# A macaron encoder layer on eight cores: the first load's queue and order, norm sums partly on GpSimd, and moved steps in the mixing stage

**Trace summary.** The page is one execution under the profiler, slowest core; times in us unless marked ns, Lnnn a source line. Parts: engine busy times, 40 slices in busy tenths (PEclk is TensorE's granted clock), DMA queues, the critical chain, the costliest instruction groups (busy, mean ns, idle before and its releaser), DMA issues.

```text
span 1450.6 us, 23849 instructions; the slowest of 8 cores (1445.1 to 1450.6 us)
## 1 busy us (share of the span) xinstructions
PE 1419.3 (98%) x8189; PEld 777.2 (54%) x8189; DVE 608.4 (42%) x1159; ACT 391.4 (27%) x640; POOL 139.3 (10%) x214
## 2 busy tenths in 40 slices
PE   5999999999999999998999999999999999999999
PEld 2555555555555455555666555555555555555554
DVE  3436226223422485565555344563252251253235
ACT  5620110111011356556554222442101101101110
POOL 2010000000000045561000000000000000000000
PEclk9999999999999999999999999999999999999999
DMA  9743410321011341226434812224404204200014
GB/s 227 173 66 49 72 31 15 51 52 30 1 30 30 93 191 27 25 31 106 67 67 59 247 30 44 66 47 78 79 2 73 45 1 73 45 1 1 1 37 203
DMA packets 61172, 93.04 MB, mean 64 GB/s; under 512 B 42912, under 2 KB 44512, under 8 KB 59776
## 3 DMA queue, kind: packets, MB, share of 16 engines
q0 software_dynamic: 17936, 57.32, 22.4%
q1 hardware_dynamic: 43120, 34.20, 8.0%
HBM read 114.97 MB, written 18.38 MB: 92 GB/s over the span
## 4 chain that ended last, share of the span: by engine, by line
PE 89%; DMA 3%; SPq 2%; issue 2%; DVE 2%; POOL 1%; ACT 1%; DVEq 0%; POOLq 0%; ACTq 0%
PE ps L505 44%; PE ps L566 22%; PE ps L1085 4%; PE ps L1090 4%; PE ps L1106 4%; PE ps L1010 2%; PE ps L836 2%; DMA qT<-yt 2%; PE ps L448 1%; PE ps L771 1%; PE ps L1023 1%; PE ps L923 1%; PE ps L966 1%; SPq L700 1%; DMA X<-xin 1%
## 5 line engine op out<-in xcount | busy, mean ns | idle before, releaser
L505 PE MATMUL ps<-hT,ring 128*128 128x448 bf16 (+1 forms) x3520 | 651.1, 348 | 4.2 <-DVE hT L462 3.9
L505 PEld LDWEIGHTS ps<-hT,ring 128*128 128x128 bf16 x3520 | 344.5, 98 | 308.8 <-issue 7.8
L519 DVE TENSOR_TENSOR Abuf<-ps,sl 128x448 bf16<-128x448 f32 (+1 forms) x220 | 134.0, 611 | 481.1 <-PE ps L505 463.8
L566 PE MATMUL ps<-Abuf,Wo 128*128 128x448 bf16 (+1 forms) x1760 | 330.9, 347 | 0.0
L518 ACT ACTIVATE sl<-ps 128x448 bf16<-128x448 f32 (+1 forms) x220 | 116.7, 533 | 727.1 <-PE ps L505 720.2
L566 PEld LDWEIGHTS ps<-Abuf,Wo 128*128 128x128 bf16 x1760 | 172.2, 98 | 151.1
L570 DVE SCALAR_TENSOR_TENSOR X<-ps,X 128x448 f32<-128x448 f32 (+1 forms) x320 | 195.5, 611 | 114.9 <-PE ps L566 113.4
L394 POOL DMA_DIRECT2D ring<-wst x71 | 38.2, 539 | 903.6 <-PE ps L505 608.3
L462 DVE SCALAR_TENSOR_TENSOR hT<-X,colv,rstd 128x448 bf16<-128x448 f32 (+1 forms) x120 | 76.6, 669 | 37.9 <-ACT rstd L459 37.9
L1010 PE MATMUL ps<-hT,ring 128*128 128x448 bf16 (+1 forms) x320 | 63.7, 342 | 0.1
L1085 PE MATMUL ps<-hT,ring 128*128 128x448 bf16 (+1 forms) x320 | 63.6, 342 | 0.0
(11 more groups left out here) (104 smaller groups left out, 803.4 us busy)
## 6 DMA issues: line engine op xcount, KB each, us to landing
ring<-wst POOLq DMA_DIRECT2D x63, 512.0 KB, 6.3
Wo<-wo POOLq DMA_DIRECT2D x12, 768.0 KB, 9.9
xsp<-X SPq DMA_DIRECT2D x5, 1792.0 KB, 6.1
X<-xsp SPq DMA_DIRECT2D x5, 1792.0 KB, 17.6
X<-xin POOLq DMA_DIRECT2D x8, 896.0 KB, 29.9
y_out<-X SPq DMA_DIRECT2D x6, 896.0 KB, 3.6
ring<-wst POOLq DMA_DIRECT2D x8, 384.0 KB, 10.0
Wo<-wo POOLq DMA_DIRECT2D x4, 512.0 KB, 5.6
```

Of the source, the lines that this page charges most:

```text
L505: P.pe(lambda: T.matmul(ps[:, bks[x][half], 0:n], lhsT=w[:, kc, 128 * half:128 * half + 128], rhs=hT[:, kc, c0s[g]:c0s[g] + n], start=(kc ...
L519: P.dve(lambda: V.tensor_tensor(out=Abuf[:, jj, c0s[g]:c0s[g] + n], in0=ps[:, bu, 0:n], in1=slt[i][:, 0:n], op=ALU.mult), r=[bank[bu], r_s ...
L566: P.pe(lambda: T.matmul(ps[:, bk, 0:n], lhsT=Wo[b][:, jj, 128 * m:128 * m + 128], rhs=Abuf[:, jj, c0s[g]:c0s[g] + n], start=(jj == 0), sto ...
```

**Timings so far.**

| | before |
|---|---|
| median of 3 runs | 1452.57 us (lowest 1451.29) |
| profiled execution | 1451.66 us, span of its slowest core 1450.6 us |
| spans of the eight cores | 1445.1 to 1450.6 us |
| PE / DVE / ACT / POOL busy | 98% / 42% / 27% / 10% |
| granted TensorE clock | 1.00 on every core |
| chain that ended last | PE 89%, DMA 3%, SP queue 2%, issue 2%, DVE 2%, POOL 1%, ACT 1% |

**Reference program.**

```python
def half_swiglu(x, g, w_in, w_out):
    h = rmsnorm(x, g)                        # x * rsqrt(mean(x*x) + eps) * g
    gate, up = jnp.split(h @ w_in, 2, axis=-1)
    return x + 0.5 * ((jax.nn.silu(gate) * up) @ w_out)

x = half_swiglu(x, norm_ffn1, ffn1_w_in, ffn1_w_out)            # D_MODEL 1024, D_FF 2816
h = rmsnorm(x, norm_mix)
u, q, k, v, ga, gb = jnp.split(h @ w_in, SPLITS, axis=-1)
q, k = rmsnorm(q, q_norm), rmsnorm(k, k_norm)                   # 16 query heads, 2 kv heads, head dim 64
ya = multiscale_pool(u, ...)                                    # windows 2, 4, 8, 16
yb = swa(q, k, v, sinks)                                        # 64-query blocks, 192 keys
x = x + (sigmoid(ga + b0) * (ya @ w_pool_proj) + sigmoid(gb + b1) * (yb @ w_attn_proj)) @ w_out
x = half_swiglu(x, norm_ffn2, ffn2_w_in, ffn2_w_out)
```

**Patch.** The four loads of the first group of X go out from SyncE (`x0`), and every ring load carries a dependence on the first of them. In the first pass the first two gate blocks of group 0 run as one interleaved pair, the third and fourth follow, and group 1 comes after that; groups 3 and 4 are fed two groups ahead. For `n3`, and for groups 3 and 4 of `n1`, GpSimd adds the squares of blocks 0 to 6, and TensorE sums over partitions with two matmuls (the accumulated tile and block 7) instead of eight. The last group of `n2` gets its own `rstd` tile. In the mixing stage one `hT` write is let go at a step instead of two, `u` of group 0 is taken in another order, the attention output has three tiles instead of two, two output stores leave from GpSimd, the resources of the cached keys and values are split in halves, and some last steps of the pooling branch are moved. The last block of the output is computed and stored in two halves, the two before it singly. SyncE has 24 semaphores for its transfers instead of 12.

```diff
-    P = Prog(nc)
+    P = Prog(nc, {"sp": 24, "pool": 12})
...
-            P.dma("pool", lambda: nc.gpsimd.dma_start(out=ring[...], in_=wst[i, :, 0:w_]), w=[r_ring[sl_]])
+            P.dma("pool", lambda: nc.gpsimd.dma_start(out=ring[...], in_=wst[i, :, 0:w_]), w=[r_ring[sl_]], extra=x0[0:1])
...
-    load_x(0, 2)
+    x0 = [P.dma("sp", lambda a=a: nc.sync.dma_start(out=X[0][:, a:a + 2, :], in_=xin[:, 0, a:a + 2, :]), w=rX[0][a:a + 2])
+          for a in range(0, KC, 2)]
...
-        lagq.append(mm)
+        if key != "n3" and not (key == "n1" and g >= 3):
+            lagq.append(mm)
+            return
+        if key == "n3":
+            ac, rac = accL, r_sl[0:2]
+            ab, rab = (accB, r_accB) if g % 2 == 0 else (accM, r_sl[2])
+        else:
+            ac, rac = accX, r_sq[0:2]
+            ab, rab = sqt[2 + g % 2], r_sq[2 + g % 2]
+        if kc == 0:
+            sqp[g] = (t, rt)
+        elif kc < KC - 1:
+            src, rsrc = (sqp[g][0], [sqp[g][1]]) if kc == 1 else (ac, rac)
+            dst, rdst = (ab, [rab]) if kc == KC - 2 else (ac, rac)
+            P.gps(lambda: G.tensor_tensor(out=dst[:, 0:n], in0=src[:, 0:n], in1=t[:, 0:n], op=ALU.add), ...)
+        else:
+            def mm2():
+                P.pe(lambda: T.matmul(ps[:, sbk, 0:n], lhsT=cb[:, 0, :], rhs=ab[:, 0:n], start=True, stop=False), ...)
+                P.pe(lambda: T.matmul(ps[:, sbk, 0:n], lhsT=cb[:, 0, :], rhs=t[:, 0:n], start=False, stop=True), ...)
+                norm_fin(key, g, lo, n, gcol, sbk)
+            lagq.append(mm2)
...
+        if key == "n2" and g == NG - 1:
+            rs, rrs = rst2, r_rst2
...
         def first_pass1():
             feed(0)
             tick(0)
             drain(8)
-            gate_multi([(0, 0)], 0, True)
+            post = gate_multi([(0, 0), (1, 1)], 0, post=False)
             feed(1)
-            post = gate_multi([(1, 1)], 0, post=False)
             tick(0)
-            drain(8)
+            drain(3)
             post()
+            drain(3)
             gate_multi([(2, 2)], 0)
-            feed(2)
-            gate_multi([(0, 0), (1, 1)], 1)
-            gate_multi([(2, 2)], 1)
+            drain(2)
             gate_multi([(3, 3)], 0)
-            tick(0)
-            drain(8)
-            gate_multi([(3, 3)], 1)
-            for g in range(2, NG):
-                if g + 1 < NG:
-                    feed(g + 1)
+            for g in range(1, NG):
+                if g == 1:
+                    feed(2)
+                if 3 <= g + 2 < NG:
+                    ahead.append(g + 2)
                 gate_multi([(0, 0), (1, 1)], g)
                 tick(0)
                 drain(4)
                 gate_multi([(2, 2)], g)
+                while ahead:
+                    feed(ahead.pop())
                 drain(8)
                 gate_multi([(3, 3)], g)
...
+                end = last and store and g == NG - 1 and m == KC - 1
+                for (a, z) in ([(0, n // 2), (n // 2, n)] if end else [(0, n)]):
...
-                    step = 2 if g == NG - 1 else 4
+                    step = 4 if g < NG - 1 else 2 if m < 6 else 1
...
     def next_step():
-        drain(2)
+        drain(1)
...
-        k = ucnt["y"] % 2
+        k = ucnt["y"] % 3
...
             drain(1)
+            tick(0)
             norm_sq("n3", g, m, lo_, n, C_G3)
-            tick(2)
```

More of the change, by code:

```diff
@@ L48, with __init__ @@
 class Prog:
-    def __init__(self, nc, ndma=12):
+    def __init__(self, nc, ndma):
         self.nc = nc
@@ L55, in __init__ @@
         self.ccount = {e: 0 for e in self.csem}
-        self.dpool = {q: [[nc.alloc_semaphore("d_%s%d" % (q, i)), 0] for i in range(ndma)] for q in ("sp", "pool")}
+        self.dpool = {q: [[nc.alloc_semaphore("d_%s%d" % (q, i)), 0] for i in range(ndma[q])] for q in ("sp", "pool")}
         self.dnext = {"sp": 0, "pool": 0}
@@ L94, in add @@
         if dma:
-            slot = self.dpool[eng][self.dnext[eng] % self.ndma]
+            slot = self.dpool[eng][self.dnext[eng] % self.ndma[eng]]
             self.dnext[eng] += 1
@@ L229, in build @@
         rst.append(t)
+    cur += 128
     m0 = cur
@@ L236, in build @@
         PT.append(t)
+    yt3, e = at("yt3", [128, 4, 128], BF16, e)
     assert e <= m0
@@ L277, in build @@
         vtm.append(t)
+    rst2, e = at("rst2", [128, GW], F32, e)
+    mend = m0 + 8 * TM * 2 + 4 * KC * GW * 2
+    accB, e = at("accB", [128, GW], BF16, mend)
+    e = scr + NSQ * 2 * GW
+    accL, e = at("accL", [128, GW], F32, e)
+    accM, e = at("accM", [128, GW], BF16, e)
+    accX, e = at("accX", [128, GW], F32, scr)
     e = x_off
@@ L320, in build @@
     r_sq = [R("sq%d" % i) for i in range(NSQ)]
+    r_rst2 = R("rst2")
     r_sqx = [R("sqx%d" % i) for i in range(8)]
     r_sl = [R("sl%d" % i) for i in range(3)]
+    r_accB = R("accB")
     r_rst = [R("rst%d" % i) for i in range(2)]
@@ L339, in build @@
     r_PT = [R("PT0"), R("PT1")]
-    al_mT = [rX[NG - 1], r_ub[1], r_ub[1] + r_SS, r_SS + r_ub[0], r_ub[0] + r_ktm + r_vtm]
-    al_tg, al_yt = r_sq[0:2], r_sq[2:4]
+    al_mT = [rX[NG - 1], r_ub[1], r_ub[1] + r_SS, r_SS + r_ub[0], r_ub[0] + r_ktm + r_vtm + [r_rst2]]
+    al_tg = r_sq[0:2]
     al_PT = [[r_sq[3]] + r_sl, [r_sl[2]] + r_rst]
     r_tg, r_hb = R("tg"), R("hbg")
-    yts, r_yts = [yt, yt2], [R("yt"), R("yt2")]
+    yts, r_yts = [yt, yt2, yt3], [R("yt"), R("yt2"), R("yt3")]
+    al_y = [r_sq[2:4], [], r_rst[1:2]]
     r_dn2 = [R("dn0"), R("dn1")]
@@ L347, in build @@
     r_pb = [R("pb0"), R("pb1")]
-    r_ks, r_vs, r_us, r_kn = R("ksT"), R("Vs"), R("usT"), R("kns")
+    r_us, r_kn = R("usT"), R("kns")
+    r_ks, r_vs = [R("ksT0"), R("ksT1")], [R("Vs0"), R("Vs1")]
     r_vn = [[R("Vn%d%d" % (s, p)) for p in range(2)] for s in range(2)]
@@ L393, in pump @@
             w_ = 1536 if BA <= i < BB else 2048
-            P.dma("pool", lambda: nc.gpsimd.dma_start(out=ring[:, 2048 * sl_:2048 * sl_ + w_], in_=wst[i, :, 0:w_]), w=[r_ring[sl_]])
+            P.dma("pool", lambda: nc.gpsimd.dma_start(out=ring[:, 2048 * sl_:2048 * sl_ + w_], in_=wst[i, :, 0:w_]), w=[r_ring[sl_]], extra=x0[0:1])
             st["next"] += 1
@@ L434, in build @@
     ng_ = {"sq": ()}
+    sqp = {}
     def norm_sq(key, g, kc, lo, n, gcol, x=False):
@@ L451, in mm @@
                 norm_fin(key, g, lo, n, gcol, sbk)
-        lagq.append(mm)
-    def norm_fin(key, g, lo, n, gcol, sbk):
[L455 to L459, removed]
+        if key != "n3" and not (key == "n1" and g >= 3):
[12 more added lines that the diff above has]
+            dst, rdst = (ab, [rab]) if kc == KC - 2 else (ac, rac)
+            P.gps(lambda: G.tensor_tensor(out=dst[:, 0:n], in0=src[:, 0:n], in1=t[:, 0:n], op=ALU.add), r=rsrc + [rt], w=rdst,
+                  extra=ng_["sq"])
+        else:
+            def mm2():
+                P.pe(lambda: T.matmul(ps[:, sbk, 0:n], lhsT=cb[:, 0, :], rhs=ab[:, 0:n], start=True, stop=False),
+                     r=[rab, r_cb], w=[bank[sbk]])
+                P.pe(lambda: T.matmul(ps[:, sbk, 0:n], lhsT=cb[:, 0, :], rhs=t[:, 0:n], start=False, stop=True),
+                     r=[rt, r_cb], w=[bank[sbk]])
+                norm_fin(key, g, lo, n, gcol, sbk)
+            lagq.append(mm2)
+    def norm_fin(key, g, lo, n, gcol, sbk):
+        if key == "n2" and g == NG - 1:
+            rs, rrs = rst2, r_rst2
+        else:
+            i = cnt["rst"] % 2
+            cnt["rst"] += 1
+            rs, rrs = rst[i], r_rst[i]
+        P.act(lambda: S.activation(out=rs[:, 0:n], in_=ps[:, sbk, 0:n], func=AF.Ln, bias=cv_[:, C_EPS:C_EPS + 1]),
+              r=[bank[sbk], r_c], w=[rrs], extra=ng_["sq"])
+        P.act(lambda: S.activation(out=rs[:, 0:n], in_=rs[:, 0:n], func=AF.Exp, scale=-0.5), r=[rrs], w=[rrs])
         for kc in range(KC):
@@ L463, in stt @@
                     out=hT[:, kc, C0[g] + lo:C0[g] + lo + n], in0=X[g][:, kc, lo:lo + n],
-                    scalar=cv_[:, gcol + kc:gcol + kc + 1], in1=rst[i][:, 0:n], op0=ALU.mult, op1=ALU.mult),
-                    r=[rX[g][kc], r_rst[i], r_c], w=[rh[g][kc]])
+                    scalar=cv_[:, gcol + kc:gcol + kc + 1], in1=rs[:, 0:n], op0=ALU.mult, op1=ALU.mult),
+                    r=[rX[g][kc], rrs, r_c], w=[rh[g][kc]])
                 if kc == KC - 1:
@@ L529, in feed @@
                 norm_sq("n1", g, kc, 0, GW, C_G1, True)
+        ahead = []
         def first_pass1():
@@ L564, in out_proj @@
                 bk = nb(FB6 if last and gcol_next is not None else FB)
[L565 to L568, removed]
+                end = last and store and g == NG - 1 and m == KC - 1
                 rx_ = [rX[g][m]]
[L570 to L573, removed]
+                for (a, z) in ([(0, n // 2), (n // 2, n)] if end else [(0, n)]):
+                    if a:
+                        bk = nb(FB)
+                    for jj in range(len(js)):
+                        P.pe(lambda: T.matmul(ps[:, bk, 0:z - a], lhsT=Wo[b][:, jj, 128 * m:128 * m + 128],
```

(53 more changed lines are left out.)

**Forecast.** The prediction took TensorE, busy for 98% of the span, to bound the kernel almost everywhere. Its terms, 7.7 + 4.5 + 2.5 + 0.5 = 15.2 us saved, gave 1437.4 us, range 1429 to 1446.

**Effect.** New time over old: 0.996, so close to no change.

The changed kernel takes 1446.08 us (median of 6 runs) against 1452.84 us before: ratio 0.996, 95% interval 0.9944 to 0.9976. That is 6 to 7 us faster where 15.2 us were forecast. The profiled execution shows that the gain is a difference of two larger numbers.

A forecast was written before the change was run, and what follows sets the result against it.

The forecast's parts named there:

- the risk: First 60 us: group 3 squares and GpSimd's adds delay silus and weight issues, TensorE starves; 10 us there, 1457 us overall.
- the adds are hidden: Norm sums: six GpSimd adds per group, 6 us, stay hidden behind the 12 us of 64 w_out matmuls.
- The removed matmuls: Third norm and groups 3 and 4 of first norm: 42 sum-of-squares matmuls fewer on TensorE, 7.7 us saved.
- The first pair of gate blocks: First pass: four matmuls per hT write, so its 32 take about 6.2 us instead of 7.63, 1.5 us saved.
- The load of X0: Kernel head: X0 issued at once by SyncE, ring behind its first piece; first gate matmul 3 to 4 us earlier.
- Mixing and attention: TensorE's waits of 4.7 us for rstd and 2.2 us for dn: moved steps and third tile save perhaps 2.5 us.
- The split last store: End of the kernel: splitting the last output store saves 0.5 us.

**Why the gain was 6 us and not 15.**

**The main cause.** GpSimd, which in the changed kernel sums squares of the first norm, also issues the weight loads, and it does both in one order. Its adds for group 3 stood behind the second half of the first load of `Wo` (the weights of the output projection), and that issue waited 36.3 us for the first half to land, because both halves carried one dependence. TensorE stood idle for 10.07 us, its clock fell to half, and the stage up to the first output projection took 114.1 us instead of 104.7 us. The tests of this were made on a base that took 1445.88 us, the changed kernel with plain copies in place of the transfers that transpose the attention output. With a dependence for each half alone, it took 1436.35 us; with those two groups summed on TensorE again, 1435.74 us. Both runs kept the clock at 1.00. The forecast had named 1437.4 us, but that the two agree is luck: the terms came out otherwise, as follows.

**Where the prediction failed: the risk was seen the wrong way round.** It said that the adds are hidden because they take 6 us against 12 us of matmuls, which speaks of a stage with nothing else in GpSimd's queue. It then feared that the adds would hold up the weight loads, at 10 us in the first 60 us. The weight loads held up the adds; that this cost 10 us too is chance. The waits of the kernel before had the number:

```profile
POOL Wo L492 <- DMA Wo<-wo: 108.7, 8, 35.0
```

GpSimd already waited up to 35.0 us there and TensorE did not suffer, since nothing that it needed stood behind that issue. The change put such work there.

**The removed matmuls: right for the third norm, nothing for the first.** For the third norm 5.4 us were forecast; the `w_out` stage, from its first to its last matmul, went from 63.5 to 58.8 us, 4.7 us. GpSimd's adds of 448 columns took 1.03 us there, as estimated, and hid in the stage: TensorE was busy for 64.98 of the 65 us from 910 to 975 us. For the two groups of the first norm 2.3 us were forecast. There, with the queue free, VectorE writes hT beside the adds, four of six adds took 1.23 us, and the six took 7.7 us instead of 6. TensorE waited twice 1.14 us for the sums, which is the same 2.3 us given back.

**The first pair of gate blocks: forecast 1.5 us less, in fact 3.6 us more.** The prediction took 0.19 us for a matmul, from a solid stretch far into the kernel, and so 6.2 us for the first 32. At the start matmuls are slower. In the kernel before the first eight gate matmuls start 0.37 us apart, until 20.85 us, and the others 0.19 us apart; in the changed kernel 18 of the first 32 start 0.37 us apart, until 25.25 us. The spacing is again 0.37 us from 66.1 to 69.5 us, where the clock is granted at half; the clock column of the profile shows 1.00 in the first 25 us and does not tell of it, so the level itself is not on record there. From the first gate matmul to the matmul behind the 32nd 7.5 us passed before and 11.1 us after, 1.6 us of them the wait for weights. Where no weights were waited for, in the run with the ring not held back, it was 8.7 us. No run put the old order of the first blocks back, so what the pairing itself costs stays open.

**The load of X0: forecast 3 to 4 us earlier, in fact 1.1 us.** SyncE issued X0 at 1.52 us, but GpSimd had issued it at 1.57 us in the kernel before, so nothing was to be gained there. The first gate matmul moved from 17.92 to 16.86 us. Behind its first two matmuls TensorE waited 1.56 us for weights, whose issue had been held back to 7.7 us; the prediction held them back and priced no wait for them. The hold-back is not a mistake in itself: with X0 on SyncE and the ring free to start at 1.6 us, X1 with it, the first gate came at 26.6 us instead of 16.2 us and the kernel took 7.4 us more (1443.74 against 1436.35 us, both with the halves of `Wo` apart). In all, with GpSimd's queue out of the way, the first pass and its load gained 1.1 us (103.6 against 104.7 us), where 6.8 us had been forecast.

**Mixing and attention: forecast 2.5 us, measured 9.0 us on the slowest core.** The prediction took the two largest waits of TensorE and a share of them. It did not follow them back. In attention VectorE's write of `mT` waited 5.4 us for a store of the pooling rows that left SyncE only at 669.7 us, behind its copies of keys and values; the change sends that store from GpSimd at 658.4 us. With the two stores on SyncE again the kernel took 1450.04 us against the base's 1445.88 us, but not all of that is the store: on five cores the clock fell to half after the idle time, which it did on no core of the kernel before. On the three cores whose clock stayed at 1.00 the attention stage took 135.2 to 136.5 us against 134.3 us in the base and 136.8 to 140.4 us in the kernel before. So the store is shown to hold 0.9 to 2.2 us of the 2.5 to 6.1 us by which the stage was longer before, depending on the core. With two writes of hT per step of the mixing stage instead of one the kernel took 1447.43 us; on the cores whose clock stayed at 1.00 that stage took 112.4 us against 111.8 us, 0.6 us of the 3.0 us. What the third output tile, the order of `u`, the separate `rstd` tile and the other moved steps hold of the rest was not separated; the cause of most of this gain stays open.

**The split last store** was forecast at 0.5 us; the last stage is 1.0 us shorter. No run took the split back alone.

**What to carry to other kernels.**

Before work is given to an engine that also issues loads, read what its queue waits for at that place, idle or not: a wait that costs nothing today becomes a wait on the critical path once something needed stands behind it. Give transfers into disjoint parts of a tile dependences of their own, above all where one engine both issues and computes. When a wait of the bottleneck engine is to be priced, follow it back over the engines to its root; here a store of a few rows, in no term of the forecast, held 0.9 to 2.2 us. Price a matmul by rows of the stretch in which it runs: 0.19 us from the middle of the kernel was 0.37 us at its start.

**What the runs showed of the hardware.**

- In TensorE's 10.07 us of idle time, up to 65.4 us, the granted clock fell to 0.50 of full speed (1.2 of 2.4 GHz); it was 0.50 from 60 to 65 us, 0.53 from 65 to 70 us, then 1.00. The 64 gate matmuls after the wait took 14.04 us; in the run with the halves of Wo apart, where the clock stayed up, the same 64 took 12.53 us. With the stores on SyncE 2.9 us of idle time in the attention stage were followed by 0.50 too, on the slowest core; of the eight cores the clock fell on five, after waits of 2.0 to 2.9 us, and stayed at 1.00 on three, after waits of 1.0 to 2.3 us.
- GpSimd's adds and VectorE's hT writes slow each other when they run at the same time. In the first norm, with the halves of Wo apart, four adds in a row took 1.23 us each instead of 1.03, and the four hT writes beside them 1.35 to 1.45 us instead of 0.68. With the sums back on TensorE no hT write of the first pass took more than 0.69 us.
- Transfers from SyncE and from GpSimd that run at the same time take from each other. With the ring held back, the four pieces of X0 landed in a median of 7.1 us; with the ring starting at 1.6 us and X1 at 2.7 us, in 13.2 us, while the bytes moved in the first 20 us were nearly equal (3.95 and 4.01 MB). The Trainium skill, "DMA: Bandwidth & Descriptors", section "SWDGE vs HWDGE vs iDMA", says that transfers issued from GpSimd and from SyncE feed different queues inside each transfer engine, and that the engine goes round between them. The landing times agree with that; no run here looked at the queues themselves.
